# First feed-forward's beginning rearranged, and a transfer of bias rows moved to the convolution stage

## Chip, cores and metric

The kernel runs on one core of a Trainium2 chip. The metric is the device time of one execution in microseconds (us), where lower is better. The kernel before took 1525.48 us (median of 3 runs, 1525.24 to 1525.50).

## What is computed

Two transformer blocks on a sequence of 256 tokens of width 1024, all in float32. Cut to what matters here:

```
# block 1
h = h + 0.5 * swiglu(rmsnorm(h), ffn1_w_in, ffn1_w_out)       # feed-forward, inner width 2816
z = rmsnorm(h) @ w_in                                          # "mix": convolution and gated attention
conv_a, conv_gt, q, k, v, r, g_lr = split(z)
y_conv = silu(layernorm(causal_conv31(conv_a * sigmoid(conv_gt)) + b_dw))
log_a = log_sigmoid(g_lr @ w_gate_up + b_gate) / 16            # decay of the gated attention
y_gla = gated_linear_attention(q, k, v, r, log_a)              # chunks of 64 tokens
h = h + concat(y_conv, y_gla) @ w_out
h = h + 0.5 * swiglu(rmsnorm(h), ffn2_w_in, ffn2_w_out)
h = h + sigmoid(rmsnorm(h) @ ple_w_gate) * (p @ ple_w_proj)
h = rmsnorm(h)
# block 2: two layers, each feed-forward, mixer, feed-forward, with shift, scale and gate
# from silu(c) @ ada_w. Mixer of layer 0: differential attention with a bias by
# relative position (rel_bias) and a factor lambda; of layer 1: spatial gating
```

## The kernel before

The residual lies in SBUF as 8 tiles of 128 features by 256 tokens. Weights come as chunks of 128 partitions by 2048 numbers (1 MB; 8 blocks of the inner dimension by 256 columns), 251 chunks in all, stage by stage. Float32 products are made from two roundings of each operand: a high part and a low part, so that a product is three matmuls (high x high, high x low, low x high). For each chunk c there are thus four steps, in three slots (c modulo 3) of the tiles `raw`, `w_hi` and `w_lo`:

- SP loads `raw` (`load`, L364 on). It waits until the low part of chunk c - 3 is made (`low_part`), and its queue is in the order of the chunks.
- ScalarE makes the high part (`split`, L527), waits for the load and until TensorE is done with chunk c - 3 (`chunks_done`), and adds one to the semaphore `hi_ready`.
- VectorE makes the low part (`split`, L972) when `hi_ready` has reached c + 1, and adds one to `lo_ready`. For six chunks of the second stage, `POOLED`, GpSimd does it instead (L494 to L498), also when `hi_ready` has reached c + 1, and adds one to `pool_lo_ready`.
- TensorE waits for the low part (`arrived`) and multiplies.

Each engine's order is written out by hand, as one program for each engine. Stage 0 is the first feed-forward: 22 chunks of gate and up columns in turn, 12 of the way down. Its first chunk is loaded in four quarters (`quarter`, 2 blocks each), with semaphores of their own: `first_hi` and `first_lo` for three quarters, while the last one counts on `hi_ready` and `lo_ready`. ScalarE squares the 8 tiles of the input (`square`, L542), TensorE sums them over the features with a matrix of constants (L1733, 8 matmuls), ScalarE takes the root (L600, L603), VectorE multiplies (L1036), ScalarE and VectorE make the high and low part of the normed tile (L618, L984), and TensorE follows tile by tile (`first_wide`, L1652 to L1656). ScalarE converts the whole second chunk ahead of the last two tiles, and VectorE's low part of it stands at the end of `norm(0)`. In `ffn(0)` VectorE multiplies the lambda inputs (L1134), TensorE makes two small groups (L1778, L1781: the sum for lambda, and the 8 bias rows by a one-hot product), and VectorE copies the rows and works out lambda's constants (`attention_constants`) before the fourth chunk's low part. ScalarE's functions for these constants (L670 to L675, with two table loads) stand before its fourth chunk too. GpSimd writes the bias rows to DRAM (L481) and then broadcasts them there into a skewed table of 1.5 MB (L483), which is read back in the stage after the next.

Stage 1, the convolution stage (`mix`), has 14 chunks, M0 to M13 in this document. M0 to M9 are the columns of `w_in`, in the order of `MIX_COLS`; `POOLED` is M4 to M9. VectorE runs 124 convolution steps meanwhile (L1304), which is why GpSimd makes those low parts. ScalarE's order in `mix` from there: sigmoid of M2 and `split` of M6; when M4 is done, copy of q (L714) and `split` of M7; when M5 and the gate's matmuls (L1861) are done, two copies and `split` of M8; when M6 and the gate's second matmuls (L1867) are done, a copy, a table load, absolute value, exponential and logarithm, and `split` of M9; when M7 and the running sums (L1875) are done, two exponentials and `split` of M10; when M8 is done, SiLU of r (L747) and `split` of M11. TensorE goes through M0 to M9 in order, with the small matmuls of L1861 after M5, L1867 after M6 and L1875 after M7.

Of the kernel before, what the change touches and what calls it, by code (L numbers as in the profile page):

```python
# [34 lines left out]
P = 128  # L35
T = 256
D = 1024
KT = D // P
# [42 lines left out]

PAIRED = [n > 0 and STAGES[n - 1][0] not in ("renorm", "ple") for n in range(len(STAGES))]
PAIRED_NO = [sum(PAIRED[:n]) for n in range(len(STAGES))]
# [47 lines left out]
def two_blocks(nc, a, out):  # L131

    with ExitStack() as ctx:
# [123 lines left out]
        first_in = [sem(f"first_in{g}") for g in range(3)] + [raw_in[0]]  # L257
        first_hi, first_lo = sem("first_hi"), sem("first_lo")
        hi_ready, lo_ready, chunks_done = (sem(s) for s in ("hi_ready", "lo_ready", "chunks_done"))
        pool_lo_ready = sem("pool_lo_ready")  # L260
# [50 lines left out]
        def low_part(c):  # L311

            if c in POOLED:
                return pool_lo_ready, c - POOLED[0] + 1
            return lo_ready, c + 1 - (len(POOLED) if c > POOLED[-1] else 0)

# [12 lines left out]
        def quarter(g, w):  # L329
            return w[:, 0, g * 2 * NC:(g + 1) * 2 * NC]  # L330

        def tail(slot, w):
# [30 lines left out]
        def _(sp):  # L363
            def load(c, src):  # L364

                s = c % SLOTS
                if c == 0:
                    for g in range(4):
                        sp.dma_start(quarter(g, raw).rearrange("p (k n) -> p k n", k=2), src[:, 2 * g:2 * g + 2, :])\
                            .then_inc(first_in[g], 16)  # L370
                    return
                if c >= SLOTS:
                    sp.wait_ge(*low_part(c - SLOTS))
                sp.dma_start(raw[:, s, 0:width(c)].rearrange("p (k n) -> p k n", k=src.shape[1]), src)\
                    .then_inc(raw_in[s], 16)
# [87 lines left out]
        def _(pool):  # L463
# [18 lines left out]
            pool.wait_ge(ev("rows_out"), 16)  # L482
            pool.dma_start(skew, bias_rows.unsqueeze(1).to_broadcast([HA, P, SKEW])).then_inc(ev("skew_out"), 16)  # L483

            pool.memset(glr, 1.0).then_inc(ev("glr_ones"), 1)
# [5 lines left out]
            for par in range(2):  # L491
                pool.memset(score[par], 0.0).then_inc(ev("score_zero"), 1)
                pool.wait_ge(ev("score_zero"), par + 1)
            for c in POOLED:  # L494
                s = c % SLOTS
                pool.wait_ge(hi_ready, c + 1)
                pool.tensor_tensor(w_lo[:, s, :], raw[:, s, :], w_hi[:, s, :].bitcast(F32), ALU.subtract)\
                    .then_inc(pool_lo_ready, 1)  # L498
# [19 lines left out]
        def _(act):  # L518
# [10 lines left out]
            def first_high(g):  # L529
                act.wait_ge(first_in[g], 16)  # L530
                act.activation(quarter(g, w_hi), quarter(g, raw), ACT.Copy).then_inc(first_hi if g < 3 else hi_ready, 1)

# [33 lines left out]
            def norm(n):  # L566
# [3 lines left out]
                if not JOINT[n]:  # L570
# [22 lines left out]
                    if n == 0:  # L593
                        first_high(0)
                        first_high(1)

# [10 lines left out]
                for k in range(KT):  # L607
                    if n == 0 and k in (0, 2):
                        first_high(2 + k // 2)
                    if n == 0 and k == 6:  # L610
                        split(1)
                    act.wait_ge(t_ready, 8 * SPLIT_NO[n] + k + 1)
                    if d is not None and k < KT - 1:
                        act.wait_ge(u_read, (KT - 1) * DEF_NO[n] + k + 1)
                    elif d is not None:
                        act.wait_ge(chunks_done, BASE[n] + 2)
                    if shift is None:
                        act.activation(xs_hi[:, k, :], xn[:, k, :], ACT.Copy).then_inc(xhi_ready, 1)  # L618
                    else:
                        act.activation(xs_hi[:, k, :], xn[:, k, :], ACT.Identity, bias=shift(k)).then_inc(xhi_ready, 1)  # L620
                if JOINT[n]:
                    act.wait_ge(ss_ready, n + 1)
                    total = bank[1][:, 0:T]
                    act.activation(rstd[:, T:2 * T], total, ACT.Ln, bias=eps_col[:, :]).then_inc(log_ready, 1)
                    act.wait_ge(log_ready, n + 1)
                    act.activation(rstd[:, T:2 * T], rstd[:, T:2 * T], ACT.Exp, scale=-0.5).then_inc(rstd_ready, 1)

            def ffn(n):
# [32 lines left out]
                else:  # L661
# [3 lines left out]
                    if n == 0:  # L665
                        act.activation(c_act[:, :], cols[:, COLS["c_2"][0]:COLS["c_2"][0] + ADA_T], ACT.Silu)\
                            .then_inc(ev("c_act"), 1)
                        act.wait_ge(ev("lam_sum"), 1)
                        act.wait_ge(ev("rows_copied"), 1)
                        act.activation(lam_e[:, :], bank[1][:, SKEW:SKEW + 2], ACT.Exp).then_inc(ev("lam_exp"), 1)  # L670
                        at = COLS["final_norm"][0]
                        act.activation(joint_g[:, :], cols[:, at:at + 2 * KT], ACT.Square).then_inc(ev("joint_sq"), 1)
                        act.wait_ge(ev("joint_sq"), 1)
                        act.activation(joint_g[:, :], joint_g[:, :], ACT.Sqrt, bias=eps_col[:, :])\
                            .then_inc(ev("joint_g"), 1)  # L675
                        act.wait_ge(ev("joint_g"), 1)
                    split(c0 + 3)
                for a in range(2, GATED + 1):
# [278 lines left out]
        def _(dve):  # L957
# [8 lines left out]
            def split(c):  # L966
# [3 lines left out]
                s = c % SLOTS  # L970
                dve.wait_ge(hi_ready, c + 1)
                dve.tensor_tensor(w_lo[:, s, 0:width(c)], raw[:, s, 0:width(c)], w_hi[:, s, 0:width(c)].bitcast(F32),  # L972
                                  ALU.subtract).then_inc(lo_ready, 1)

            def first_low(g):

                dve.wait_ge(first_hi if g < 3 else hi_ready, g + 1 if g < 3 else 1)
                dve.tensor_tensor(quarter(g, w_lo), quarter(g, raw), quarter(g, w_hi).bitcast(F32), ALU.subtract)\
                    .then_inc(first_lo if g < 3 else lo_ready, 1)

# [32 lines left out]
            def norm(n):  # L1013
                scale, shift = norm_cols(n)
                if n == 0:
                    dve.wait_ge(cols_in, 16)
                    first_low(0)
                    first_low(1)
                if n + 1 < len(STAGES) and JOINT[n + 1]:
# [15 lines left out]
                for k in range(KT):  # L1035
                    dve.scalar_tensor_tensor(out=xn[:, k, :], in0=x[:, k, :], scalar=scale(k), in1=rstd[:, 0:T],  # L1036
                                             op0=ALU.mult, op1=ALU.mult).then_inc(t_ready, 1)
                    if k:
                        lower(k - 1)
                    if n == 0 and k in (1, 3):  # L1040
                        first_low(2 + k // 2)
                lower(KT - 1)
                if n == 0:
                    split(1)

            def ffn(n):
# [84 lines left out]

                if n == 0:
                    dve.wait_ge(ev("lam_in"), 16)
                    dve.tensor_tensor(lam_in[:, 4:6], lam_in[:, 0:4:2], lam_in[:, 1:4:2], ALU.mult)\  # L1134
                        .then_inc(ev("lam_prod"), 1)
                if d:
# [11 lines left out]
                else:  # L1148
                    split(c0 + 2)
                    if n == 0:  # L1150
                        attention_constants()
                    split(c0 + 3)
                    if JOINT[n]:
# [438 lines left out]
        def _(pe):  # L1592
# [50 lines left out]
            def first_wide(s, at, hi, lo, n):  # L1643

                wh, wl = lin(s, w_hi), lin(s, w_lo)
                for k in range(KT):
                    halves = [(banks8[:, at + nb, 0:T], slice(nb * P, (nb + 1) * P)) for nb in range(2)]
                    pe.wait_ge(xhi_ready, SPLIT_AT[n] + k + 1)
                    if n == 0 and k % 2 == 0:
                        pe.wait_ge(first_lo if k < 6 else lo_ready, k // 2 + 1 if k < 6 else 1)  # L1650
                    for o, m in halves:
# [13 lines left out]

            def wide_joined(s, at, n, each):

                order = [(k, nb) for k in range(KT) for nb in range(2)] if each else \
                    [(k, nb) for nb in range(2) for k in range(KT)]
                for k, nb in order:  # L1670
                    if each and nb == 0:
                        pe.wait_ge(xhi_ready, SPLIT_AT[n] + 8 + k + 1)
                        pe.wait_ge(xs_ready, SPLIT_AT[n] + 8 + k + 1)
# [70 lines left out]
            def ffn(n):  # L1744
# [25 lines left out]
                else:  # L1770
# [3 lines left out]
                    if n == 0:  # L1774

                        pe.wait_ge(consts_in, 16)
                        pe.wait_ge(ev("lam_prod"), 1)
# [3 lines left out]
                        pe.matmul(bank[1][0:HA, 0:SKEW], table, one_hot, start=False, stop=True, skip_group_check=True)\  # L1781
                            .then_inc(ev("rows_mm"), 1)
                for a in range(3 if n in DEFER else 1, GATED):
                    arrived(c0 + a)
                    if a >= 3 and a % 2 == 0:
                        pe.wait_ge(gu_ready, s0 + a // 2 - 1)
                    elif a >= 3:
                        pe.wait_ge(silu_done, s0 + a // 2)
                    wide_joined(slot(a), GATE_UP_AT[a % 3], n, False)
                if JOINT[n]:  # L1790
# [432 lines left out]
```

## Time and profile before

| | us |
|---|---|
| median of 3 runs | 1525.48 |
| the profiled execution | 1525.89 |
| its span in the trace | 1524.1 |
| TensorE matmul busy | 1486.2 (98%) |
| VectorE busy | 1181.2 (78%) |
| ScalarE busy | 820.3 (54%) |
| GpSimd busy | 40.6 (3%) |

Times in the rows are us from the start of the span. Engines are PE (TensorE), PEld (its weight loads), DVE (VectorE), ACT (ScalarE), POOL (GpSimd), SP (SyncE); L and a number is a line of the kernel before. A row of a timeline can merge several instructions of one line. The granted clock is TensorE's, as a share of 2.4 GHz: 1.00 is the full level and 0.50 the half level, 1.2 GHz.

### The profile page before, as it was taken

The numbers are of one execution on the slowest core, as the hardware profiler recorded it, in microseconds if no ns is written. First come the engines' busy times: TensorE is split into PE (matmuls) and PEld (weight loads), VectorE is DVE, ScalarE is ACT, GpSimd is POOL, SyncE is SP. The second block draws the span as 40 slices with busy tenths as digits, with TensorE's granted clock in tenths as the row PEclk, the third lists the DMA queues.
The fourth block names the chain that finished last, engine by engine and source line by source line (L and its number), as shares of the span: only waits on it lengthen the run. The fifth ranks groups of instructions, "written<-read, shape, count | busy, mean of one in ns | idle before, by whom it ended". The sixth has DMA issues, their size and how long they took to land.

```text
span 1524.1 us, 22333 instructions
## 1 busy us (share of the span) xinstructions
PE 1486.2 (98%) x9264; PEld 1320.6 (87%) x9264; DVE 1181.2 (78%) x1392; ACT 820.3 (54%) x997; POOL 40.6 (3%) x38
## 2 busy tenths in 40 slices
PE   7999999799999999999999999999999999999998
PEld 6888889698888998888888888888888889988887
DVE  5888888978889878889667698888866566786654
ACT  6555355565553575553567665445655446565442
POOL 2000006000000000000000000000000000000000
PEclk9999999899999999999999999999999999999999
DMA  8988954359889559889434298897665555465551
GB/s 278 321 303 274 342 172 139 103 196 316 302 275 343 178 180 309 288 288 330 154 130 139 85 316 290 289 315 265 194 193 181 179 166 167 139 212 181 185 183 67
DMA packets 275972, 341.69 MB, mean 224 GB/s; under 512 B 6931, under 2 KB 256939, under 8 KB 275872
## 3 DMA queue, kind: packets, MB, share of 16 engines
q1 hardware_dynamic: 273904, 334.74, 66.2%
q0 software_dynamic: 1968, 5.54, 1.0%
q8 instruction: 73, 1.20, 0.3%
q14 instruction: 27, 0.22, 0.0%
HBM read 339.18 MB, written 2.63 MB: 224 GB/s over the span
## 4 chain that ended last, share of the span: by engine, by line
PE 85%; DVE 8%; ACT 4%; issue 1%; DMA 1%; SPq 0%; DVEq 0%; ACTq 0%
PE banks L1663 43%; PE banks L1664 22%; PE banks L1595 5%; PE banks L1597 5%; PE banks L1596 5%; DVE w_lo L972 2%; ACT w_hi L527 1%; DVE xn L1036 1%; DVE ada_acc L1078 1%; ACT xs L553 1%; DVE x_res L1104 1%; ACT xn L542 1%; DVE xs L985 1%; DMA raw<-in_ffn_w_in 0%; DMA ada<-in_ada_w 0%
## 5 line engine op out<-in xcount | busy, mean ns | idle before, releaser
L1663 PE MATMUL banks<-xs,w_hi 128*128 128x512 f32 x1952 | 688.8, 397 | 2.8 <-DVE w_lo L972 2.8
L972 DVE TENSOR_TENSOR w_lo<-raw,w_hi 128x2048 fp32r<-128x2048 f32 (+1 forms) x244 | 544.9, 2237 | 180.9 <-ACT w_hi L527 180.8
L527 ACT ACTIVATE w_hi<-raw 128x2048 fp32r<-128x2048 f32 (+1 forms) x250 | 466.5, 1869 | 227.4 <-PE banks L1664 185.1
L1664 PE MATMUL banks<-xs,w_lo 128*128 128x256 f32 x1952 | 548.6, 281 | 0.0
L1663 PEld LDWEIGHTS banks<-xs,w_hi 128*128 128x128 f32 x1952 | 369.1, 189 | 91.6 <-DVE w_lo L972 4.1
L1663 PE MATMUL banks<-g_pair,w_hi 128*128 128x512 f32 x1056 | 370.4, 393 | 0.0
L1664 PEld LDWEIGHTS banks<-xs,w_lo 128*128 128x128 f32 x1952 | 369.6, 189 | 0.0
L1664 PE MATMUL banks<-g_pair,w_lo 128*128 128x256 f32 x1056 | 294.7, 279 | 0.0
L1663 PEld LDWEIGHTS banks<-g_pair,w_hi 128*128 128x128 f32 x1056 | 197.9, 187 | 46.9
L1664 PEld LDWEIGHTS banks<-g_pair,w_lo 128*128 128x128 f32 x1056 | 197.9, 187 | 0.0
L1078 DVE SCALAR_TENSOR_TENSOR ada_acc<-ada,c_act,ada_acc 128x1152 f32<-128x1152 f32 x124 | 175.2, 1413 | 6.9 <-DMA ada<-in_ada_w 4.8
L648 ACT ACTIVATE gu<-banks 128x512 f32<-128x512 f32 x62 | 37.0, 597 | 145.0 <-PE banks L1664 145.0
L638 ACT ACTIVATE silu_g<-banks 128x512 f32<-128x512 f32 x60 | 35.7, 595 | 137.6 <-PE banks L1664 137.6
L1595 PE MATMUL banks<-xs,w_hi 128*128 128x256 f32 x352 | 101.9, 289 | 1.0 <-DVE xs L985 1.0
L1597 PE MATMUL banks<-xs,w_lo 128*128 128x256 f32 x352 | 99.2, 282 | 0.0
L1596 PE MATMUL banks<-xs,w_hi 128*128 128x256 f32 x352 | 99.0, 281 | 0.0
L1595 PEld LDWEIGHTS banks<-xs,w_hi 128*128 128x128 f32 x352 | 66.3, 188 | 4.0 <-issue 3.7
L1058 DVE TENSOR_TENSOR gu<-banks,gu 128x512 f32<-128x512 f32 x62 | 42.8, 690 | 34.1 <-ACT gu L648 34.1
L1596 PEld LDWEIGHTS banks<-xs,w_hi 128*128 128x128 f32 x352 | 66.5, 189 | 1.0 <-issue 1.0
L1597 PEld LDWEIGHTS banks<-xs,w_lo 128*128 128x128 f32 x352 | 66.5, 189 | 0.0
L1595 PE MATMUL banks<-cs_hi,w_hi 128*128 128x256 f32 x176 | 52.7, 299 | 4.5 <-DVE cs_lo L984 2.8
L1053 DVE TENSOR_TENSOR silu_g<-banks,silu_g 128x512 f32<-128x512 f32 x60 | 41.2, 686 | 20.5 <-ACT silu_g L638 20.5
(300 smaller groups left out, 1684.9 us busy)
## 6 DMA issues: line engine op xcount, KB each, us to landing
ada<-in_ada_w SPq DMA_DIRECT2D x128, 576.0 KB, 6.3
raw<-in_ffn_wg SPq DMA_DIRECT2D x44, 1024.0 KB, 5.4
raw<-in_ffn_wu SPq DMA_DIRECT2D x44, 1024.0 KB, 5.3
raw<-in_ffn_w_in SPq DMA_DIRECT2D x43, 1024.0 KB, 7.0
raw<-in_ffn_wd SPq DMA_DIRECT2D x32, 1024.0 KB, 5.2
raw<-in_ffn_w_out SPq DMA_DIRECT2D x16, 1024.0 KB, 5.9
raw<-in_ffn_wd SPq DMA_DIRECT2D x16, 768.0 KB, 4.8
raw<-in_attn_w_qkv SPq DMA_DIRECT2D x12, 1024.0 KB, 5.1
```

The source lines that it names most:

```text
L527: act.activation(w_hi[:, s, 0:width(c)], raw[:, s, 0:width(c)], ACT.Copy).then_inc(hi_ready, 1)
L638: act.activation(two(silu_g), sides(2 * s)[1], ACT.Copy).then_inc(gate_copied, 1)
L648: act.activation(two(gu), sides(2 * s + 1)[1], ACT.Copy).then_inc(up_copied, 1)
L972: dve.tensor_tensor(w_lo[:, s, 0:width(c)], raw[:, s, 0:width(c)], w_hi[:, s, 0:width(c)].bitcast(F32), ALU.subtract).then_inc(lo_ready, 1)
L1053: dve.tensor_tensor(two(silu_g), sides(2 * s)[0], two(silu_g), ALU.add).then_inc(gate_summed, 1)
L1058: dve.tensor_tensor(two(gu), sides(2 * s + 1)[0], two(gu), ALU.add).then_inc(up_summed, 1)
L1078: ins = dve.scalar_tensor_tensor(out=ada_acc[:, :], in0=w, scalar=by, in1=ada_acc[:, :], op0=ALU.mult, op1=ALU.add)
L1595: pe.matmul(out_, a_hi, b_hi, start=start, stop=False, skip_group_check=True)
L1596: pe.matmul(out_, a_hi, b_lo, start=False, stop=False, skip_group_check=True)
L1597: return pe.matmul(out_, a_lo, b_hi, start=False, stop=stop, skip_group_check=True)
L1663: pe.matmul(o, wh[:, k, m], pair, start=first, stop=False, skip_group_check=True)
L1664: return pe.matmul(o[:, 0:T], wl[:, k, m], pair[:, 0, :], start=False, stop=last, skip_group_check=True)
```

## The change

The sum of squares of the first norm goes over pairs (`PAIRED` of stage 0): VectorE adds the squares in three pairs, and TensorE has 5 matmuls instead of 8. All four quarters of the first chunk count on `first_hi` and `first_lo`, and ScalarE's quarter conversions 2 to 4 stand between the tiles. The second chunk is converted in two halves behind the last tile, with semaphores `second_hi` and `second_lo` (the second half's low part counts on `lo_ready`), and TensorE takes it half by half. So chunks 0 and 1 no longer count on `hi_ready`, and chunk 0 no longer on `lo_ready`; the waits of VectorE's `split` and of `low_part` are changed to fit. The lambda product goes to tile 5 of the norm; the constants of lambda on ScalarE and VectorE go behind the fourth chunk's conversions. GpSimd issues the broadcast of the bias rows when all eight tiles of the residual after stage 0 are written, ahead of its loop over `POOLED`.

```diff
-PAIRED = [n > 0 and STAGES[n - 1][0] not in ("renorm", "ple") for n in range(len(STAGES))]
+PAIRED = [n == 0 or STAGES[n - 1][0] not in ("renorm", "ple") for n in range(len(STAGES))]
...
-            return lo_ready, c + 1 - (len(POOLED) if c > POOLED[-1] else 0)
+            return lo_ready, c - (len(POOLED) if c > POOLED[-1] else 0)
...
+        def second(half, w):
+            return w[:, 1, half * 4 * NC:(half + 1) * 4 * NC]
...
-                if c >= SLOTS:
+                if c == SLOTS:
+                    sp.wait_ge(first_lo, 4)
+                elif c > SLOTS:
                     sp.wait_ge(*low_part(c - SLOTS))
...
             pool.wait_ge(ev("rows_out"), 16)
-            pool.dma_start(skew, bias_rows.unsqueeze(1).to_broadcast([HA, P, SKEW])).then_inc(ev("skew_out"), 16)
-
             pool.memset(glr, 1.0).then_inc(ev("glr_ones"), 1)
...
                 pool.wait_ge(ev("score_zero"), par + 1)
+            pool.wait_ge(x_ready, 8)
+            pool.dma_start(skew, bias_rows.unsqueeze(1).to_broadcast([HA, P, SKEW])).then_inc(ev("skew_out"), 16)
             for c in POOLED:
                 s = c % SLOTS
                 pool.wait_ge(hi_ready, c + 1)
...
             def first_high(g):
                 act.wait_ge(first_in[g], 16)
-                act.activation(quarter(g, w_hi), quarter(g, raw), ACT.Copy).then_inc(first_hi if g < 3 else hi_ready, 1)
+                act.activation(quarter(g, w_hi), quarter(g, raw), ACT.Copy).then_inc(first_hi, 1)
+
+            def second_high(half):
+                act.wait_ge(raw_in[1], 16)
+                act.activation(second(half, w_hi), second(half, raw), ACT.Copy).then_inc(second_hi, 1)
...
                     if n == 0:
                         first_high(0)
-                        first_high(1)
...
-                    if n == 0 and k in (0, 2):
-                        first_high(2 + k // 2)
-                    if n == 0 and k == 6:
-                        split(1)
+                    if n == 0 and k in (1, 2, 4):
+                        first_high(1 + k // 2)
...
+                if n == 0:
+                    second_high(0)
+                    second_high(1)
...
+                    split(c0 + 3)
+                    if n == 0:
                         act.wait_ge(ev("lam_sum"), 1)
...
-                    split(c0 + 3)
...
-                dve.wait_ge(hi_ready, c + 1)
+                dve.wait_ge(hi_ready, c - 1)
...
+            def second_low(half):
+
+                dve.wait_ge(second_hi, half + 1)
+                dve.tensor_tensor(second(half, w_lo), second(half, raw), second(half, w_hi).bitcast(F32), ALU.subtract)\
+                    .then_inc(lo_ready if half else second_lo, 1)
...
                 if n == 0:
+                    for b in range(3):
+                        add_squares(0, b)
                     dve.wait_ge(cols_in, 16)
                     first_low(0)
-                    first_low(1)
...
-                    if n == 0 and k in (1, 3):
-                        first_low(2 + k // 2)
+                    if n == 0 and k in (1, 2, 4):
+                        first_low(1 + k // 2)
+                    if n == 0 and k == 5:
+                        dve.wait_ge(ev("lam_in"), 16)
+                        dve.tensor_tensor(lam_in[:, 4:6], lam_in[:, 0:4:2], lam_in[:, 1:4:2], ALU.mult)\
+                            .then_inc(ev("lam_prod"), 1)
                 lower(KT - 1)
                 if n == 0:
-                    split(1)
+                    second_low(0)
+                    second_low(1)
...
                     split(c0 + 2)
+                    split(c0 + 3)
                     if n == 0:
                         attention_constants()
-                    split(c0 + 3)
...
-            def wide_joined(s, at, n, each):
-
-                order = [(k, nb) for k in range(KT) for nb in range(2)] if each else \
+            def wide_joined(s, at, n, each, halves=False):
+
+                order = [(k, nb) for k in range(KT) for nb in range(2)] if each or halves else \
                     [(k, nb) for nb in range(2) for k in range(KT)]
                 for k, nb in order:
+                    if halves and nb == 0 and k % 4 == 0:
+                        pe.wait_ge(lo_ready if k else second_lo, 1)
```

The three lines of GpSimd's loop without a sign are the same in both kernels.

## Rows read from the trace of the kernel before

**Rows 1.** The page: busy time (us, share, instructions) and the chain that ended last.
```profile
PE 1486.2 (98%) x9264; PEld 1320.6 (87%) x9264; DVE 1181.2 (78%) x1392; ACT 820.3 (54%) x997; POOL 40.6 (3%) x38
...
PE 85%; DVE 8%; ACT 4%; issue 1%; DMA 1%; SPq 0%; DVEq 0%; ACTq 0%
```

**Rows 2.** Timeline of TensorE, beginning: start, duration, engine, line, operation, [idle before <-releaser].
```profile
13.63 0.39 PE L1652 MATMUL banks<-xs,w_hi 128*128 128x256 f32 x1 [3.62 <-ACT xs L618]
...
24.61 0.50 PE L1663 MATMUL banks<-xs,w_hi 128*128 128x512 f32 x1
```

**Rows 3.** Timeline of VectorE, beginning.
```profile
20.42 0.77 DVE L984 TENSOR_TENSOR xs<-xn,xs 128x256 fp32r<-128x256 f32 x2 [1.13 <-ACT xs L618]
21.10 2.29 DVE L972 TENSOR_TENSOR w_lo<-raw,w_hi 128x2048 fp32r<-128x2048 f32 x1
```

**Rows 4.** Windows, line L1595 (first of three matmuls): stretch, length, busy (count), clock.
```profile
234.40:240.10 5.70, 4.48 (x17) 3.01 (x16) 1.00 0.60 187
```

**Rows 5.** GpSimd's lines L497 and L483: duration ns min/median/max, first and last start.
```profile
L497 POOL TENSOR_TENSOR w_lo<-raw,w_hi x6: 4587/4624/4636, 225.2 to 261.6; 128x2048 fp32r<-128x2048 f32 x6
...
L483 POOL DMA_DIRECT2D skew_scratch<-bias_rows_scratch x1: 1126/1126/1126, 32.1 to 32.1; - x1
```

**Rows 6.** Timeline of ScalarE, beginning.
```profile
10.42 1.38 ACT L531 ACTIVATE w_hi<-raw 128x512 fp32r<-128x512 f32 x2 [3.05 <-DMA raw<-in_ffn_w_in]
11.71 0.46 ACT L600 ACTIVATE rstd<-banks,eps_col 128x256 f32<-128x256 f32 x1
```

**Rows 7.** Windows: length, busy of PE, PEld, DVE, ACT, POOL; granted clock, DMA share, GB/s.
```profile
12.00:15.00 3.00, 1.36 (x10) 1.25 (x10) 2.79 (x7) 2.44 (x6) 0.00 (x0) 0.99 1.10 349
...
25.20:28.50 3.30, 3.30 (x12) 2.82 (x11) 1.58 (x7) 2.28 (x4) 0.52 (x1) 0.50 1.07 380
...
291.70:301.40 9.70, 5.81 (x23) 5.12 (x24) 9.67 (x21) 6.96 (x13) 0.00 (x0) 0.50 0.34 110
```

**Rows 8.** DMA issues of 205 to 275 us and of 20 to 50 us: KB, us to landing.
```profile
raw<-in_w_in SPq DMA_DIRECT2D x6, 1024.0 KB, 5.3
...
skew_scratch<-bias_rows_scratch POOLq DMA_DIRECT2D x1, 1536.0 KB, 12.8
```

**Rows 9.** Timeline of ScalarE, convolution stage: conversions of M6 to M11, and SiLU.
```profile
234.56 1.92 ACT L527 ACTIVATE w_hi<-raw 128x2048 fp32r<-128x2048 f32 x1 [3.31 <-PE banks L1597]
...
240.70 1.91 ACT L527 ACTIVATE w_hi<-raw 128x2048 fp32r<-128x2048 f32 x1
...
249.75 1.90 ACT L527 ACTIVATE w_hi<-raw 128x2048 fp32r<-128x2048 f32 x1
...
259.60 1.90 ACT L527 ACTIVATE w_hi<-raw 128x2048 fp32r<-128x2048 f32 x1
...
264.10 1.92 ACT L527 ACTIVATE w_hi<-raw 128x2048 fp32r<-128x2048 f32 x1
...
269.06 0.60 ACT L747 ACTIVATE ada<-banks 128x512 f32<-128x512 f32 x1
269.55 1.91 ACT L527 ACTIVATE w_hi<-raw 128x2048 fp32r<-128x2048 f32 x1
```

**Rows 10.** Timeline of TensorE, convolution stage: the small groups between chunks, and a long wait.
```profile
245.80 3.63 PE L1861 MATMUL banks<-xn,arena 128*16 128x256 f32 x16
...
255.23 1.13 PE L1867 MATMUL banks<-arena 17*128 17x256 f32 x4
...
262.04 1.05 PE L1875 MATMUL banks<-consts_sb,arena 128*128 128x128 f32 x8
...
295.04 1.22 PE L1941 MATMUL banks<-arena,ones_c 128*128 128x256 f32 x2 [5.26 <-DVE arena L1394]
```

**Rows 11.** Timeline of TensorE behind that wait: the same line, three matmuls apart.
```profile
298.01 0.41 PE L1597 MATMUL banks<-cs_hi,w_lo 128*128 128x256 f32 x1
...
298.65 0.41 PE L1597 MATMUL banks<-cs_hi,w_lo 128*128 128x256 f32 x1
```

**Rows 12.** VectorE's line L1345: duration ns min/median/max, first and last start.
```profile
L1345 DVE TENSOR_TENSOR ada<-arena x4: 678/680/2411, 264.3 to 267.9; 128x512 f32<-128x512 f32 x4
```

## The prediction before the change was measured

> **What bounds the kernel now.** I read the page first: its busy shares and its chain of waits both say TensorE, with 98% of the span busy and 85% of the chain [rows 1]. So time can be won or lost only where TensorE stands still or runs at its lower clock. Next I read the timelines of the first 30 us, because most of the edits are there, and then the timelines of the convolution stage (the second stage, 211 to 310 us), because the last edit moves a transfer there and because that stage holds the only loop that GpSimd works for TensorE. In the beginning the reader is to see TensorE starting its second weight chunk at 24.61, behind two small matmul groups [rows 2], with a low part that VectorE began at 21.10 [rows 3]. In the convolution stage the reader is to see TensorE without a gap: 48 matmuls of a chunk in 5.70 us, 0.119 us each [rows 4], because GpSimd makes a chunk's low part directly after ScalarE has made its high part (GpSimd begins at 225.2) [rows 5] and so is a chunk and a half ahead.
>
> **The beginning.** The squares: with three sums of pairs, TensorE has 5 ones-matmuls instead of 8, but ScalarE only took up the root at 11.71, behind two quarter conversions of which the first waited for its DMA [rows 6]. So the earlier sum gives nothing of itself; that the second quarter's conversion now goes behind the root gives its 0.7 us (the two together took 1.38 [rows 6]). From there VectorE is the path. Its last low part of the normed input ended at 21.19, with a stall of 1.13 because ScalarE converted the whole second chunk in between [rows 3]. In the new order that conversion comes last, so the 1.13 goes; added are one quarter's low part on this path (a quarter of 2.29, 0.6), and, as estimates, 0.2 for the small product of the lambda inputs and 0.4 for a wait on the quarter conversion that now stands in the loop. 21.19 - 0.7 - 1.1 + 0.6 + 0.2 + 0.4 = 20.6. Half of the second chunk's low part is 1.15 and begins some 0.6 later, when ScalarE has done its half: 22.4. TensorE does the two small groups meanwhile and starts the second chunk at about 22.4 instead of 24.61: 2.2 us won. Then the new order puts the fourth chunk's conversion ahead of the attention constants and their two table loads, so that the fifth chunk's high part comes some 2 us later than before, while TensorE wants it 2 us earlier. As an estimate from the same durations its low part is done at about 39 and TensorE arrives at 39.3 to 41, so this costs 0 to 1.5. TensorE's clock was at the half level from 25.2 to 28.5 [rows 7]; a stretch of 3.3 us costs 1.5, and the other pacing of the first chunk can lose it or add another. Together -4 to +1; I take -2.4, the start's gain with a little of the clock.
>
> **The rows' copy.** The broadcast of the bias rows to DRAM (1.5 MB, 12.8 us to land [rows 8]) leaves the beginning and is issued by GpSimd when the first stage's residual is finished, ahead of GpSimd's loop over the six weight chunks of the convolution stage. GpSimd's issue takes 1.1 us and the loop's first chunk was taken up at 225.2 [rows 5], well after that stage's end, so nothing queues behind it. A weight chunk lands in 5.3 us there [rows 8]; neither reader of the copy comes before the next stage. I cost the move at nothing. The cover is the slack of the weight loads; without it, it would be a few us once.
>
> **The count that was not changed.** This is the large term. The first chunk's last quarter and the second chunk no longer count on the semaphore of high parts. VectorE's wait for chunk c was lowered from c + 1 to c - 1 to fit. GpSimd's wait in its loop still asks for c + 1. Counted in the new way that is reached when chunk c + 2 is converted. So for the six chunks M4 to M9 of the convolution stage (M0 is its first) GpSimd waits for a high part two chunks later than it needs, and with three slots ScalarE may convert chunk c + 2 only after TensorE is done with chunk c - 1. GpSimd's 4.62 us [rows 5] and ScalarE's conversion, hidden before, now stand between every two chunks. Queued behind GpSimd's wait are the next low parts; SP's load of chunk c + 3 waits for the low part too, and lands in time, since 5.3 us is less than the chunk of 5.70 and what follows it. ScalarE's order does not lock up: before each wait for chunk c's end it has converted c + 2.
>
> The gap before each chunk is read from when TensorE was free and when ScalarE had ended the conversion two chunks on [rows 4, 9, 10], plus 4.62 and 0.15 for two hand-overs (an estimate from the 0.1 to 0.2 between a cause and its follower in these rows):
> M4: M3 ends at 234.40, M6 is converted at 236.48: 2.08, so 6.85.
> M5: M4's end 240.10, copy of q, M7 converted 242.61: 2.51, so 7.28.
> M6: the gate matmuls end at 249.43, M8 converted 251.65: 2.22, so 6.99.
> M7: the gate's second matmuls end at 256.36; table load, three functions, M9 converted 261.50: 5.14, so 9.91.
> M8: the running sums end at 263.09, M10 converted 266.02: 2.93, so 7.70.
> M9: M8's end, 0.1, then SiLU copy and M11, 269.06 to 271.46: 2.50, so 7.27.
> The sum is 46.0. VectorE cannot hide it: its convolution steps run ahead, but then it waits for the logarithm that follows M6 and for the scores that follow M9.
>
> Behind gaps like these the clock falls. After TensorE's longest standstill of the stage it was at half level (1.2 of 2.4 GHz) from 291.7, and stayed there beyond TensorE's return at 295.04, until 301.4 [rows 7, 10]; there a matmul took 0.213 (three from 298.01 to 298.65) [rows 11]. So s us at the low level lose s x (1 - 0.119 / 0.213) = 0.44 s. The rows give s = 3.3 and s = 6.4 [rows 7]; I take the middle, 4.85, since a chunk comes back dense but at any moment: 2.1 for each of six chunks, 12.8, with 8.7 and 16.9 as ends.
>
> One more price could enter. A first product of VectorE with two SBUF inputs took 2.41 us instead of 0.68 while GpSimd was at work [rows 12]; GpSimd was not longer then, its six lie within 4.59 and 4.64 [rows 5]. So I count VectorE as the one held, and after the running sums it has time: nothing. If GpSimd were the one to wait, it would be up to 4.3 once, at M8, where four such products and a low part now meet it. The Trainium skill says that GpSimd's SBUF interfaces are shared with VectorE, with contention from VectorE instructions with two SBUF inputs (GPSIMD Engine Reference, 1. Specifications); the trace agrees that there is contention. By that rule alone either could be held, and the sum would be 0 or 4.3 higher.
>
> **Sum.** The profiled run took 1525.9 (span 1524.1 and 1.8 around it), 0.4 above the median of 1525.5. 1525.9 - 2.4 + 46.0 + 12.8 = 1582.3; against the median 1581.9, so 1582. With the ends of the unknown terms: 1525.5 - 4 + 46 + 8.7 = 1576 to 1525.5 + 1 + 46 + 4.3 + 16.9 = 1594.
>
> **Rivals.** (1) The clock holds over gaps of 7 to 10 us: 1525.5 - 2.4 + 46.0 = 1569. For it: after the 3.6 us gap ahead of 13.63 [rows 2] the clock was at its full level until 15 [rows 7]; against it the low level at 291.7, within a standstill of 5.3 [rows 7, 10]. 7%.
> (2) Every chunk runs wholly at the low level: 48 x 0.213 - 5.70 = 4.5 each, 27.1 in all: 1596. Against it: both low stretches of the rows ended while TensorE was busy [rows 7]. 8%. The Trainium skill describes such a kernel, in which each burst after a wait runs at the low clock (TensorE: Matmul & The Clock Gate, HAM oscillation); by that rule the time is this rival's, and the trace shows it in part.
> (3) Not slower: the six gaps are absorbed because VectorE's convolution, not TensorE, ends the stage; then only the beginning's gain is left, 1525.5 - 2.4 = 1523. It would decide if TensorE had more than 46 us of slack against VectorE there. For it: TensorE stood 5.3 us waiting for VectorE late in the stage [rows 10]. Against it: VectorE's own order waits for M6 and M9. 4%.
> (4) The change does what it says and GpSimd's count fits after all: also 1523. Against it: its wait has no counterpart of VectorE's new number. 2%.
>
> **How the numbers follow.** The forecast has 79%, the rivals 21%. Within 0.2% (3 us, about what a measurement of this kernel can tell from no change) and faster come only from (3) and (4): 0.05 faster, 0.01 same, 0.94 slower. The range reaches from just under rival 1 to rival 2: 1567 to 1596.
>
> **What would show it.** GpSimd's six conversions still 4.6 us each, but each released by the conversion two chunks later; TensorE with waits of about 7 us before M4 to M9 put down to GpSimd, 10 before M7; granted clock at half level after each; the stage 55 to 63 us longer and every later stage unchanged. In the beginning: second chunk begun at 22 to 23. I am wrong if TensorE runs M4 to M9 without gaps, or if the beginning loses more than 1 us.

## The result, and the profile after

The forecast was 1582. The profiled execution took 1579.16, its span 1577.4, 53.3 us more than the span before.

The page of the changed kernel: busy time, granted clock in tenths over 40 slices, and the chain.

```profile
PE 1500.2 (95%) x9258; PEld 1332.2 (84%) x9258; DVE 1185.8 (75%) x1396; ACT 820.4 (52%) x998; POOL 39.8 (3%) x38
...
PEclk9999997779999999999999999999999999999999
...
PE 84%; DVE 6%; ACT 5%; issue 2%; POOL 1%; DMA 0%; SPq 0%; DVEq 0%; ACTq 0%
```

Against [rows 1] TensorE is less busy by share, though it has 14 us more busy time: three slices of 39 us each at a lower clock, the seventh to ninth (237 to 355 us), lie in the convolution stage. GpSimd, which was nowhere in the chain, has 1% of it. Which wait that is, the view of the waits from 230 to 330 us names (who waited for whom; us in total, times, the longest):

```profile
POOL w_lo L503 <- ACT w_hi L533: 88.4, 6, 26.7
...
PE banks L1614 <- POOL w_lo L503: 44.9, 6, 9.8
DVE arena L1356 <- ACT arena L742: 32.0, 1, 32.0
```

Six waits of TensorE for GpSimd, 44.9 us, where the kernel before had none. GpSimd itself waits for ScalarE's conversions, and VectorE waits 32.0 us for ScalarE's logarithm (L742). The timelines of GpSimd, ScalarE and TensorE around M4 and M5, and TensorE's first matmul of M6 to M9, show the order:

```profile
231.70 4.51 POOL L503 TENSOR_TENSOR w_lo<-raw,w_hi 128x2048 fp32r<-128x2048 f32 x1 [26.72 <-ACT w_hi L533]
247.19 4.50 POOL L503 TENSOR_TENSOR w_lo<-raw,w_hi 128x2048 fp32r<-128x2048 f32 x1 [10.98 <-ACT w_hi L533]
```

```profile
229.71 1.91 ACT L533 ACTIVATE w_hi<-raw 128x2048 fp32r<-128x2048 f32 x1 [3.31 <-PE banks L1616]
244.72 0.60 ACT L725 ACTIVATE arena<-banks 128x512 f32<-128x512 f32 x1 [13.10 <-PE banks L1616]
245.21 1.90 ACT L533 ACTIVATE w_hi<-raw 128x2048 fp32r<-128x2048 f32 x1
```

```profile
236.26 0.58 PE L1614 MATMUL banks<-xs,w_hi 128*128 128x256 f32 x1 [6.65 <-POOL w_lo L503]
...
251.74 0.58 PE L1614 MATMUL banks<-xs,w_hi 128*128 128x256 f32 x1 [7.06 <-POOL w_lo L503]
...
269.74 0.58 PE L1614 MATMUL banks<-w_hi,xs 128*128 128x256 f32 x1 [6.84 <-POOL w_lo L503]
...
289.25 0.58 PE L1614 MATMUL banks<-w_hi,xs 128*128 128x256 f32 x1 [9.77 <-POOL w_lo L503]
...
305.28 0.58 PE L1614 MATMUL banks<-xs,w_hi 128*128 128x256 f32 x1 [7.55 <-POOL w_lo L503]
...
320.42 0.58 PE L1614 MATMUL banks<-xs,w_hi 128*128 128x256 f32 x1 [7.06 <-POOL w_lo L503]
```

M4's low part begins at 231.70, when ScalarE has converted M6 (229.71 + 1.91), though M4's own high part was made two conversions before M6's. M5's begins at 247.19, when ScalarE has converted M7, and that conversion had to wait until TensorE was done with M4. So ScalarE's 2 to 5 us and GpSimd's 4.5 us lie between any two chunks. Before, the conversions stood in the same places [rows 9], but GpSimd was ahead of them [rows 5].

Windows within M4 of the changed kernel (columns as in [rows 7]):

```profile
236.30:241.70 5.40, 5.40 (x25) 5.40 (x26) 5.40 (x15) 0.00 (x0) 0.00 (x0) 0.50 0.61 194
241.70:244.60 2.90, 2.90 (x25) 2.78 (x23) 2.90 (x9) 0.00 (x0) 0.00 (x0) 0.98 0.01 3
```

The chunk starts at the half level and is at the full level only for its last 2.9 us. M4 to M9 took, from their first matmul to the small group behind them, 8.42, 7.54, 8.62, 7.42, 8.08 and 7.25 us (M4 and M8, which no small group follows, to the end of their last matmul). Together that is 47.3, where 6 x 5.70 = 34.2 stood before [rows 4]: 13.1 us more. Of these, 0.3 are the ends of M4's and M8's last matmuls, which the next chunk covered before; the rest goes with the lower clock.

The beginning went the other way. TensorE's start of the second chunk, VectorE's last low part of a tile and the second chunk's two halves, and the clock:

```profile
21.30 0.47 PE L1682 MATMUL banks<-xs,w_hi 128*128 128x512 f32 x1
```

```profile
18.98 0.43 DVE L1001 TENSOR_TENSOR xs<-xn,xs 128x256 fp32r<-128x256 f32 x1 [0.15 <-ACT xs L625]
19.93 2.36 DVE L995 TENSOR_TENSOR w_lo<-raw,w_hi 128x1024 fp32r<-128x1024 f32 x2 [0.52 <-ACT w_hi L541]
```

```profile
13.50:16.50 3.00, 2.83 (x14) 2.58 (x13) 3.00 (x9) 1.67 (x4) 0.00 (x0) 0.50 1.09 343
...
25.20:28.50 3.30, 3.30 (x21) 2.90 (x20) 1.99 (x1) 1.28 (x1) 0.00 (x0) 1.00 1.07 403
```

The second chunk starts at 21.30 instead of 24.61 [rows 2], the stall of 1.13 us [rows 3] is down to 0.15, and the stretch of 25.2 to 28.5 us, which was at the half level [rows 7], is at the full one. The low stretch in the first chunk (13.5 to 16.5) is not new. The kernel before had one there as well:

```profile
15.00:18.20 3.20, 2.91 (x14) 2.77 (x14) 3.20 (x10) 1.59 (x5) 0.00 (x0) 0.50 0.62 194
```

So of two low stretches in the beginning one is left. The first matmul of M0 came at 206.50 instead of 211.38: 4.9 us won, of which the earlier start of the second chunk is 3.3 and the stretch that is gone about 1.5 (3.3 us at the prediction's 0.44 per us). The account is then -4.9 + 44.9 + 13.1 = 53.1, of the 53.3 between the two spans. Behind the stage nothing changed: a conversion of the next feed-forward that stood at 416.16 stands at 469.33, 53.2 later.

### The profile page after: what moved, and what is told of

It reads as the page before. It is cut to its first block, busy times and chain, and to the rows that moved or that the text cites. A ratio compares the mean times of both kernels' runs of the same rounds, so it can differ in the third digit from the quotient of the medians.

```text
span 1577.4 us, 22328 instructions
## 1 busy us (share of the span) xinstructions
PE 1500.2 (95%) x9258; PEld 1332.2 (84%) x9258; DVE 1185.8 (75%) x1396; ACT 820.4 (52%) x998; POOL 39.8 (3%) x38
## 4 chain that ended last, share of the span: by engine, by line
PE 84%; DVE 6%; ACT 5%; issue 2%; POOL 1%; DMA 0%; SPq 0%; DVEq 0%; ACTq 0%
PE banks L1682 43%; PE banks L1683 22%; PE banks L1614 5%; PE banks L1616 5%; PE banks L1615 5%; ACT w_hi L533 2%; POOL w_lo L503 1%; DVE w_lo L983 1%; DVE xn L1054 1%; ACT xs L563 1%; ACT xn L552 1%; DVE xs L1002 1%; PE banks L1754 0%; PE banks L2032 0%; DVE x_res L1127 0%
## 5 line engine op out<-in xcount | busy, mean ns | idle before, releaser
L1682 PEld LDWEIGHTS banks<-xs,w_hi 128*128 128x128 f32 x1952 | 368.4, 189 | 91.5 <-DVE w_lo L983 4.0
L1614 PE MATMUL banks<-xs,w_hi 128*128 128x256 f32 x352 | 106.2, 302 | 29.3 <-POOL w_lo L503 28.3
L1615 PE MATMUL banks<-xs,w_hi 128*128 128x256 f32 x352 | 102.4, 291 | 0.0
L1614 PEld LDWEIGHTS banks<-xs,w_hi 128*128 128x128 f32 x352 | 70.2, 199 | 33.1 <-POOL w_lo L503 29.1
L1615 PEld LDWEIGHTS banks<-xs,w_hi 128*128 128x128 f32 x352 | 70.4, 200 | 1.0 <-issue 1.0
L1614 PE MATMUL banks<-w_hi,xs 128*128 128x256 f32 x160 | 48.8, 305 | 17.6 <-POOL w_lo L503 16.6
```

The source lines that it names most:

```text
L1614: pe.matmul(out_, a_hi, b_hi, start=start, stop=False, skip_group_check=True)
L1615: pe.matmul(out_, a_hi, b_lo, start=False, stop=False, skip_group_check=True)
L1682: pe.matmul(o, wh[:, k, m], pair, start=first, stop=False, skip_group_check=True)
```

## Experiments

Two theories stand against each other: **the count** (GpSimd's wait asks for two conversions more than it needs, and the rest follows) and **the broadcast** (the moved transfer holds the convolution stage). The experiments on them come first. Those on the parts of the beginning follow, on a kernel in which the wait fits. Ratios are to the kernel before, run on the same chip in the same rounds.

**The count alone, on the kernel before.**

```diff
-                pool.wait_ge(hi_ready, c + 1)
+                pool.wait_ge(hi_ready, c + 3)
```

> The kernel before with one number changed: GpSimd waits for the high part two chunks later (c + 3 on the old count), nothing else of the change. Theory (the count): the six waits of M4 to M9, 44.9 us in the changed kernel, and the low clock behind them, 12.9 us, come without any other edit: 1525.5 + 58 = 1583, 1580 to 1586. Rival (the moved broadcast holds the convolution stage): nothing of it is moved here, 1525 to 1530.

Measured: 1582.69 us, ratio 1.0375 (1.0358 to 1.0392). The view of the waits of this kernel has the same row:

```profile
PE banks L1595 <- POOL w_lo L497: 45.0, 6, 9.8
```

One number, with none of the change's edits, makes the whole loss of the stage: 58.0 us against the kernel before, whose median beside it was 1524.74.

**The broadcast back in the beginning, on the changed kernel.** The line that issues it goes back behind GpSimd's wait for `rows_out`, and the wait for the residual goes.

> The changed kernel with the broadcast of the bias rows put back to the beginning. Theory (the count): the waits stay, 1580, within 2 us. Rival (the broadcast contends with the weight loads or with GpSimd's queue in the convolution stage): most of the 58 us go, 1521 to 1530.

Measured: 1580.35 us, ratio 1.0359 (1.0342 to 1.0376), with 45.0 us of the same six waits, as the count has it. The broadcast theory falls.

**One late instead of two, on the changed kernel.**

```diff
-                pool.wait_ge(hi_ready, c + 1)
+                pool.wait_ge(hi_ready, c)
```

> The changed kernel with GpSimd's wait one lower: it then asks for one chunk more than it needs instead of two. Theory (the count, by ScalarE's order): M4 waits 1 us more, M8 about 3, the others about nothing, since ScalarE's next conversion falls into the chunk ahead; about 4 us above a kernel without waits, 1524 to 1527. Rival (each unit of the count costs alike): half of 58 us is left, about 1550.

Measured: 1527.48 us, ratio 1.0011 (1.0002 to 1.0021), 0.5 above the expected range and far from the rival's 1550. The waits are 4.0 us in two places, M4 (1.04) and M8 (2.99), as ScalarE's order says; TensorE's timeline at M8 and the windows after it:

```profile
262.93 0.58 PE L1614 MATMUL banks<-xs,w_hi 128*128 128x256 f32 x1 [2.99 <-POOL w_lo L503]
```

```profile
263.00:266.00 3.00, 3.00 (x15) 3.00 (x16) 3.00 (x2) 2.88 (x10) 3.00 (x1) 0.53 0.57 190
266.00:269.50 3.50, 3.50 (x32) 3.50 (x31) 3.50 (x3) 0.00 (x0) 1.87 (x1) 1.00 0.50 169
```

I had left out that the clock falls here too: some 3 us at the half level, 1.3 us by the price of 0.44 per us. The waits and that are 5.3, and so is the difference of this span (1525.8) to that of the fitted kernel below (1520.5).

**The gap ahead of M4 and M5 filled, on the changed kernel.** The results of the added matmuls are read by nobody.

```diff
                 for j in range(10):
+                    for _ in range(7 if j in (4, 5) else 0):
+                        pe.matmul(bank[MISC][:, :], ones_d[:, :], consts[:, 0:4, :], start=True, stop=True,
+                                  skip_group_check=True)
                     arrived(c + j)
```

> The changed kernel with seven matmuls of constants, whose results nobody reads, ahead of M4 and of M5, where TensorE waits 6.65 and 7.06 us. The waits stay. Theory (the lower clock behind a wait): M4 and M5, which took 8.35 and 7.5 us, take 5.7 each, 4.4 us less in all: 1575.5, 1574.5 to 1577. Rival (a chunk behind a wait is slower for another reason, such as GpSimd's or ScalarE's access to the same tiles): 1580.

Measured: 1576.34 us, ratio 1.0332 (1.0316 to 1.0348), 3.6 us below the changed kernel, where 4.4 had been expected. Windows over M4 and M5:

```profile
236.50:242.30 5.80, 5.64 (x47) 5.65 (x48) 5.80 (x16) 0.00 (x0) 0.10 (x1) 1.00 0.58 184
...
250.00:256.00 6.00, 6.00 (x50) 5.67 (x50) 1.30 (x4) 0.30 (x1) 0.00 (x0) 1.00 0.56 175
```

With TensorE kept busy through the wait, both chunks run at the full level and in about their old time. So what these chunks lose behind a wait is the clock, not an access of another engine, and without the standstill it didn't fall.

**GpSimd's wait made to fit.** This and the following start from the changed kernel.

```diff
-                pool.wait_ge(hi_ready, c + 1)
+                pool.wait_ge(hi_ready, c - 1)
```

> The changed kernel with GpSimd's wait lowered from c + 1 to c - 1, as VectorE's was. Theory (the count): all waits before M4 to M9 go and the clock stays full, what is left is the beginning's gain of 4.9 us: 1520.6, 1519.5 to 1522, below both kernels. Rival (part of the stage's 58 us is the broadcast or the new beginning): 1525 or more.

Measured: 1521.34 us, ratio 0.9972 (0.9962 to 0.9982). No wait for GpSimd is left in the stage, and what the beginning gains stands alone: 3.9 us less than the median of the kernel before beside it (1525.24). That is a small gain, 0.28%, but the interval lies below 1.

**The broadcast back in the beginning, on the fitted kernel.** The edit is that of the run with the broadcast above.

> The same with the broadcast of the bias rows back in the beginning: the moved transfer alone. If the beginning is bound by TensorE, it is hidden in either place: 1520.6, within 0.5. If the earlier start needs the DMA queues free: the seventh chunk lands late as before and costs up to 3 us, 1521 to 1524.

Measured: 1521.55 us, ratio 0.9974 (0.9966 to 0.9983): no difference to the fitted kernel. Between 20 and 150 us its place shows only in ScalarE's waits for weight loads, which are there with the broadcast early and absent with it late, while TensorE's longest wait for a low part was 0.4 us with it early and 0.2 with it late:

```profile
ACT w_hi L532 <- DMA raw<-in_ffn_w_in: 7.0, 2, 6.7
```

**The squares summed by TensorE again, on the fitted kernel.** `PAIRED` as before, and VectorE's three sums left out.

> The same as the fitted kernel, but with eight squares summed by TensorE instead of three pairs. By my step (the root waits for a quarter's DMA, not for the sum) it costs nothing, 1520.6. In the changed kernel the root was taken up at 9.99, 0.02 us after the five matmuls' end at 9.96; with eight, they ended at 10.02 before. So at most 0.5: 1520.6 to 1521.1. Rival (the sum is what the root waits for, and three matmuls of 0.6 us are three fewer): 1522.5.

Measured: 1519.96 us, ratio 0.9964 (0.9950 to 0.9977): not slower. ScalarE's timeline has a wait that it did not have before:

```profile
11.07 0.47 ACT L609 ACTIVATE rstd<-banks,eps_col 128x256 f32<-128x256 f32 x1 [1.14 <-PE banks L1752]
```

So in this execution the root does wait for the sum, by more than the 0.5 that I allowed, and the second chunk starts at 22.36, 0.7 later than in the fitted kernel (21.62). It isn't so each time. In the last experiment below, which sums the same eight squares, ScalarE takes up the root 0.13 us behind the quarter's conversion:

```profile
10.31 0.47 ACT L608 ACTIVATE rstd<-banks,eps_col 128x256 f32<-128x256 f32 x1
```

The two executions differ in how fast the sum's matmuls went: they are 0.43 us apart until 10.17 here and until 8.58 there, and 0.22 apart from then on. The first quarter's DMA varies too (ScalarE takes up the first quarter at 9.30 to 10.59 in the profiles of the changed kernel and of those made from it). The total doesn't show the 0.7, which is below the spread of this kernel's runs (1519.11 to 1521.73).

**The second chunk in one piece, on the fitted kernel.** One conversion, one low part, and TensorE waits for the whole.

> The same as the fitted kernel, but the second chunk converted in one piece behind the last tile. Its low part then ends at about 23.1 to 23.5 instead of half of it at 21.2: the second chunk starts 2 us later, and TensorE's clock may fall once more, 1.5: 1522.5 to 1524.5. Rival (the two small groups and the rest fill the time): 1521.

Measured: 1524.87 us, ratio 0.9999 (0.9990 to 1.0007): the whole gain is gone. That is 0.4 us above the expected range. TensorE's timeline and the windows:

```profile
23.57 0.57 PE L1680 MATMUL banks<-xs,w_hi 128*128 128x512 f32 x1 [2.08 <-DVE w_lo L994]
```

```profile
23.50:25.00 1.50, 1.43 (x5) 1.26 (x6) 1.50 (x1) 1.49 (x4) 0.00 (x0) 0.60 0.19 46
25.00:28.50 3.50, 3.50 (x15) 2.98 (x15) 2.38 (x2) 1.72 (x1) 0.00 (x0) 0.68 1.07 376
```

There is a wait of 2.08 us for the low part, and the low level is back behind it, in the dense part.

**Lambda's constants ahead of the fourth chunk again, on the fitted kernel.**

> The fitted kernel with lambda's constants put back ahead of the fourth chunk's conversions. The constants then hold that conversion some 4 us while TensorE comes 3.3 us earlier than before: before, the fourth chunk's low part ended at 33.7 and TensorE took it at 37.5. Theory: this cover of 3.8 us is used up by the earlier start of 4.9, about 1 us of wait: 1522 to 1523. Rival (enough slack is left): 1521.3, within 0.5.

Measured: 1521.17 us, ratio 0.9978 (0.9969 to 0.9987): no difference to the fitted kernel, where 1522 to 1523 had been expected. TensorE's wait for a whole low part was 0.3 us, not 1: the cover is just used up.

**The fewest edits: the fitted kernel without pairs and with the broadcast early.**

> The fitted kernel without the pairs of squares and with the broadcast in the beginning: left of the change are the second chunk in halves behind the last tile, the quarters between the tiles and the constants' place. Theory (these carry the whole gain): 1520 to 1521.8. Rival (pairs and broadcast each hide behind the other, and together they count): 1523 or more.

Measured: 1520.34 us, ratio 0.9975 (0.9966 to 0.9983). Pairs and broadcast together do nothing that can be measured.

More of the change, by code:

```diff
@@ L258, in two_blocks @@
         first_hi, first_lo = sem("first_hi"), sem("first_lo")
+        second_hi, second_lo = sem("second_hi"), sem("second_lo")
         hi_ready, lo_ready, chunks_done = (sem(s) for s in ("hi_ready", "lo_ready", "chunks_done"))
@@ L975, in first_low @@
             def first_low(g):
-                dve.wait_ge(first_hi if g < 3 else hi_ready, g + 1 if g < 3 else 1)
+                dve.wait_ge(first_hi, g + 1)
                 dve.tensor_tensor(quarter(g, w_lo), quarter(g, raw), quarter(g, w_hi).bitcast(F32), ALU.subtract)\
-                    .then_inc(first_lo if g < 3 else lo_ready, 1)
+                    .then_inc(first_lo, 1)
+            def second_low(half):
+                dve.wait_ge(second_hi, half + 1)
+                dve.tensor_tensor(second(half, w_lo), second(half, raw), second(half, w_hi).bitcast(F32), ALU.subtract)\
+                    .then_inc(lo_ready if half else second_lo, 1)
             def low(out_lo, t, hi, shift=None):
@@ L1130, in fold @@
                             .then_inc(folded, 1)
[L1132 to L1135, printed above, removed]
                 if d:
@@ L1649, in first_wide @@
                     if n == 0 and k % 2 == 0:
-                        pe.wait_ge(first_lo if k < 6 else lo_ready, k // 2 + 1 if k < 6 else 1)
+                        pe.wait_ge(first_lo, k // 2 + 1)
                     for o, m in halves:
@@ L1774, in ffn @@
                     if n == 0:
-                        pe.wait_ge(consts_in, 16)
                         pe.wait_ge(ev("lam_prod"), 1)
@@ L1782, in ffn @@
                             .then_inc(ev("rows_mm"), 1)
+                        pe.wait_ge(consts_in, 16)
                 for a in range(3 if n in DEFER else 1, GATED):
-                    arrived(c0 + a)
+                    if c0 + a > 1:
+                        arrived(c0 + a)
                     if a >= 3 and a % 2 == 0:
@@ L1788, in ffn @@
                         pe.wait_ge(silu_done, s0 + a // 2)
-                    wide_joined(slot(a), GATE_UP_AT[a % 3], n, False)
+                    wide_joined(slot(a), GATE_UP_AT[a % 3], n, False, c0 + a == 1)
                 if JOINT[n]:
```

## The prediction, point by point

**The count.** It held as put: each of the six gaps came out 0.14 to 0.22 us shorter than worked out. The sum of 46.0 was 44.9. Of the 1.1 too much, 0.7 are GpSimd's instruction (six times 4.50 us here and 4.62 before), and the rest are the hand-overs and ScalarE's ends. The count alone on the kernel before and the fitted wait on the changed one show the cause from both sides. The run with one late instead of two shows that the price follows ScalarE's order and not the number.

**The clock.** 12.8 was put, 13.1 measured, and the filled gap shows the mechanism. That the size came out so closely is in part luck: single chunks took between 1.55 us (M9) and 2.92 us (M6) more, and the mean of six fell near the middle of the two stretches that the prediction had. Rivals 1 and 2 fall: the clock doesn't hold over such gaps, and no chunk ran wholly at the low level. The Trainium skill describes a kernel whose every burst after a wait starts at the low clock (TensorE: Matmul & The Clock Gate, HAM oscillation). The trace agrees that all six chunks start there, and not that they stay there, which rival 2 took from it: M4 had the low level for 5.4 of 8.4 us.

**VectorE and GpSimd.** The term of nothing was right. One of VectorE's four products with two SBUF inputs took 5.00 us instead of 0.68 while GpSimd made M8's low part (300.73 to 305.23), and GpSimd took 4.50 as in the other five; VectorE had the time:

```profile
L1364 DVE TENSOR_TENSOR ada<-arena x4: 681/685/5002, 299.0 to 300.8; 128x512 f32<-128x512 f32 x4
```

The contention that the Trainium skill states (GPSIMD Engine Reference, 1. Specifications) is thus seen once more, and VectorE is the one whose instruction grew, as in [rows 12].

**The beginning.** This step was mis-sized: -2.4 was put, with -4 as its end, and -4.9 measured in the profiled execution; by the medians of the fitted kernel the gain is 3.9. The second chunk began at 21.30, ahead of the sign of 22 to 23. It came 1.1 earlier than the 22.4 that was worked out, because the first quarter landed earlier in that execution: ScalarE took up the root at 9.99, where the working had it at about 11. In the profile of the fitted kernel with the early broadcast, where the root is at 11.13, the second chunk begins at 22.41. The term that was too small is the clock's: the low stretch of 25.2 to 28.5 us is gone, about 1.5 us, of which "a little" had been counted. The prediction also read only that one low stretch in the beginning, where the kernel before had two. That the earlier sum gives nothing of itself holds in the totals, but not in every execution (the root's wait of 1.14). The gain needs the second chunk's halves, since it is gone without them, and needs neither pairs nor broadcast. What the halves close is the gap ahead of the second chunk, and the clock stayed up with it. The quarters' new places between the tiles were not tried by themselves.

**The broadcast.** Nothing in either place, as put, by the two runs with it back in the beginning.

**The constants.** The cost of 0 to 1.5 was 0: TensorE had no wait for the fifth chunk.

**Not slower.** Rivals 3 and 4 fall with the six waits. VectorE could not absorb them: it waited 32.0 us for the logarithm itself. That every later stage is unchanged held as well.

## What to carry to other kernels

Whoever takes increments off a shared semaphore has to go through every wait on it, on every engine: here a wait that asked for two too many gave right numbers, locked nothing up and only made the stages serial. The price of such a wait comes from the order of the engine that it now waits for, not from the number in the wait: two too many cost 58 us here, one too many some 5. Behind the new standstills of TensorE the lower clock added 13.1 us to 44.9. A short gap ahead of a dense stretch can be worth more than its length: the one of 2.08 us ahead of the second chunk cost 3.5, with the lower clock behind it.

## What the runs showed that I had not expected

GpSimd's subtraction took 4.50 us with TensorE standing (all six, changed kernel) and 4.59 to 4.63 with TensorE at work on weights (fitted kernel); with TensorE on the filling matmuls, which read constants, it was 4.51 and 4.52. Why stays open.

The clock also fell around a wait of 2.99 us (one late, M8, with a group of small matmuls just ahead of it) and behind one of 2.08 (the second chunk in one piece, with two small groups ahead of it), so the gap that costs the clock need not be as long as the 5.26 of [rows 10]. The length of the gap alone doesn't settle it: TensorE's wait ahead of the first tile was 1.98 us both in the changed kernel, where the clock was at the half level from 13.5 to 16.5, and in the kernel with the fewest edits, where it stayed at the full level:

```profile
12.00:16.00 4.00, 2.99 (x19) 2.52 (x20) 3.82 (x10) 2.76 (x7) 0.00 (x0) 1.00 1.10 348
```
